# Input projection by seven products: the order of GpSimd's stream sum and of VectorE's first weight sums

**Profile.** How to read it: one execution, slowest core, us unless ns; L and a number is a source line. 1 busy time by engine, 2 the same in 40 slices (tenths; PEclk the granted TensorE clock), 3 DMA queues, 4 the chain that set the end, 5 groups by cost and what they waited for, 6 DMA issues and landing times.

```text
span 2211.1 us, 33023 instructions
## 1 busy us (share of the span) xinstructions
PE 2158.2 (98%) x12331; PEld 1838.0 (83%) x12331; DVE 1501.2 (68%) x2224; ACT 943.4 (43%) x1882; POOL 1188.1 (54%) x582
## 2 busy tenths in 40 slices
PE   6999999999999999999999999999999999999997
PEld 4788888877899988897887898888897887888885
DVE  6834777554666692897746677677996728777676
ACT  3254663011556610644743555412545725455311
POOL 4747403776477677745016644577653037444673
PEclk9999999999999999999999999999999999999999
DMA  8322102522133333232002222322221012222221
GB/s 324 151 77 90 55 30 86 190 86 96 58 115 115 110 140 136 78 115 77 1 14 83 96 100 92 115 95 92 99 92 62 1 39 86 93 89 115 95 95 57
DMA packets 32776, 206.78 MB, mean 94 GB/s; under 512 B 4080, under 2 KB 4336, under 8 KB 11632
## 3 DMA queue, kind: packets, MB, share of 16 engines
q1 hardware_dynamic: 32192, 200.27, 24.7%
q10 hardware_dynamic: 432, 4.46, 0.5%
HBM read 202.61 MB, written 2.10 MB: 93 GB/s over the span
## 4 chain that ended last, share of the span: by engine, by line
PE 88%; DVE 6%; DMA 1%; issue 1%; ACT 1%; DVEq 1%; POOL 0%; SPq 0%; ACTq 0%; POOLq 0%
PE PS L1118 18%; PE PS L1120 18%; PE PS L1119 18%; PE PS L1560 5%; PE PS L1572 5%; PE PS L1375 3%; PE PS L1373 3%; PE PS L1374 3%; PE PS L1586 3%; PE PS L1449 2%; PE PS L1451 2%; PE PS L1450 2%; PE PS L1248 1%; PE PS L1251 1%; PE PS L1250 1%
## 5 line engine op out<-in xcount | busy, mean ns | idle before, releaser
L665 POOL TENSOR_TENSOR w_hi<-raw,zero_c 128x512 fp32r<-128x512 f32 (+1 forms) x135 | 281.6, 2104 | 544.5 <-PE PS L1120 543.1
L669 POOL TENSOR_TENSOR w_lo<-raw,w_hi 128x512 fp32r<-128x512 f32 (+1 forms) x135 | 366.0, 2730 | 5.8
L1118 PE MATMUL PS<-b_hi,w_hi 128*128 128x512 f32 x528 | 209.8, 397 | 1.0 <-POOL w_lo L888 1.0
L1119 PE MATMUL PS<-b_lo,w_hi 128*128 128x512 f32 x528 | 209.3, 396 | 0.0
L1120 PE MATMUL PS<-b_hi,w_lo 128*128 128x512 f32 x528 | 209.3, 396 | 0.0
L3288 DVE TENSOR_TENSOR b_lo<-a_all,b_hi 128x512 fp32r<-128x512 f32 x44 | 162.6, 3733 | 49.3 <-ACT b_hi L2446 49.3
L1118 PE MATMUL PS<-f_hi,w_hi 128*128 128x512 f32 x448 | 177.6, 396 | 0.7 <-DVE f_lo L2590 0.7
L1120 PE MATMUL PS<-f_hi,w_lo 128*128 128x512 f32 x448 | 177.6, 396 | 0.0
L1119 PE MATMUL PS<-f_lo,w_hi 128*128 128x512 f32 x448 | 177.6, 396 | 0.0
L1118 PEld LDWEIGHTS PS<-b_hi,w_hi 128*128 128x128 f32 x528 | 99.4, 188 | 25.6 <-POOL w_lo L888 1.2
L688 POOL TENSOR_TENSOR w_lo<-raw,w_hi 128x512 fp32r<-128x512 f32 x48 | 70.9, 1477 | 92.3 <-ACT w_hi L2438 92.3
(11 more groups left out here) (570 smaller groups left out, 6815.9 us busy)
## 6 DMA issues: line engine op xcount, KB each, us to landing
raw<-slabs_dram SPq DMA_DIRECT2D x161, 1024.0 KB, 4.8
aux<-ada_dram SPq DMA_DIRECT2D x18, 512.0 KB, 5.3
ada_first<-ada_dram SPq DMA_DIRECT2D x11, 512.0 KB, 14.0
cmpw<-cmpw_dram ACTq DMA_DIRECT2D x2, 2048.0 KB, 11.5
ada_late<-ada_dram SPq DMA_DIRECT2D x8, 512.0 KB, 3.3
ada_last<-ada_dram SPq DMA_DIRECT2D x8, 512.0 KB, 5.5
xT<-xT_dram SPq DMA_DIRECT2D x1, 2048.0 KB, 9.2
out_dram<-t SPq DMA_DIRECT2D x4, 512.0 KB, 2.7
```

The lines of the kernel that those rows point to most:

```text
L665: high = nc.gpsimd.tensor_tensor(w_hi[:, slot, c], raw[:, slot, c], zero[:, 0:c.stop - c.start], ALU.add)
L669: low = nc.gpsimd.tensor_tensor(w_lo[:, slot, c], raw[:, slot, c], w_hi[:, slot, c].bitcast(f32), ALU.subtract)
L1118: nc.tensor.matmul(out, a_hi_, b_hi_, start=start, stop=False)
L1119: nc.tensor.matmul(out, a_hi_, b_lo_, start=False, stop=False)
```

**Starting point.**

- time, median of 3 runs: 2214.2 us (2213.72 to 2215.6)
- the profiled execution's own time: 2212.91 us, span 2211.1 us, granted clock 0.995
- busy share of the span: TensorE 98%, VectorE 68%, GpSimd 54%, ScalarE 43%
- first of the two layers: M1 of chunk 1 starts: 917.58 us
- TensorE idle in 917 to 985 us: 2.6 us for GpSimd's low part, 2.0 us for VectorE's
- second layer: M1 of chunk 1 starts: 1567.44 us
- TensorE idle in 1567 to 1640 us: 1.9 us for GpSimd's low part, 3.5 us for VectorE's
- granted clock of 941 to 953 us: 0.86 (1.00 in the stretches beside it)

**Reference program.**

```python
h = rms_norm_2(x, g_mix)       # x: 512 x 1024
z = h @ w_in_2[layer]          # 1024 x 3072, six chunks of 512 columns
```

**Change tried.** GpSimd's stream sum for M7 moves from ahead of its first two weight low parts (M1 and M2 of chunk 1) to behind them. VectorE makes S1 and S2 of chunk 1 before it takes its two banks of chunk 0, not after. No instruction is added or removed.

```diff
@@ input_low (GpSimd)
                 x3 = in_sums[FORM["M7"]]
                 pool.wait_ge(in_formed, KD * (ct.layer + 1))
-                nc.gpsimd.tensor_tensor(x3[:], in_form[:, 4:8, 256:512], in_form[:, 0:4, 256:512], ALU.subtract
-                                        ).then_inc(xt_pool, 1)
...
                     low(n, "M2").then_inc(op_pool_low, 1)
                     if n == 0:
+                        nc.gpsimd.tensor_tensor(x3[:], in_form[:, 4:8, 256:512], in_form[:, 0:4, 256:512], ALU.subtract
+                                                ).then_inc(xt_pool, 1)
                         pool.wait_ge(xt_hi, 4 * ct.layer + 4)
@@ the layer's loop (VectorE)
+                first_sums(0)
                 dve.wait_ge(slab_used, ct.base + 2)
                 for tt in (2, 3):
                     V.tensor_scalar(z2[:, 0, tt, :], PS[:, tt, :], tok[:, tt:tt + 1], None, ALU.mult)
-                first_sums(0)
                 dve.wait_ge(xt_hi, 4 * layer + 3)
```

**Predicted.** The prediction took TensorE to bound the kernel, waiting for slabs requested when VectorE ends S3 of chunk 1. 2214.2 us plus 1.0 to 2.2 us for both layers gave about 2215.4 us, range 2212.2 to 2217.6.

**Effect.** Change in run time: +0.15%.

The changed kernel takes 2217.41 us (median of 20 runs, 2214.84 to 2221.09) against 2213.70 us for the kernel before in 20 runs (2210.66 to 2217.09). The ratio is 1.0015, 95% interval 1.0009 to 1.0022, which is 3.3 us slower (2.0 to 4.9 us); the two medians lie 3.7 us apart. The profiled execution has a span of 2215.5 us and a granted clock of 0.996, against 2211.1 us and 0.995.

What follows compares the result with a forecast made beforehand.

Steps and rivals of the forecast that it cites:

- the two exclude one another: VectorE and GpSimd, both working from SBUF: one waits out the other's instruction, as S1 ending 1.10 us after GpSimd's L747.
- VectorE's early stream sums freed: VectorE's early stream sums, no longer beside GpSimd's sum, end near 910.8 us, 2 us sooner.
- the sum then holds up the low part of the M5 stream: GpSimd's moved sum, at about 914.5 to 916.8 us, delays that low part to near 917.9 us (917.56 before).
- The prediction's rival: Freed early sums carry through, S3 ends about 1.1 us sooner per layer, M4 on time: 2212.0 us; no chance of its own.
- Two endings for S3: VectorE ends S3 of chunk 1 near 928.2 us, or near 928.8 us if GpSimd gets the memory before S1.
- TensorE's late start of M4: TensorE starts M4 some 0.4 us late, as GpSimd's low part of M4 ends near 923.7 us (923.2 before).
- the wait that the prediction named: TensorE's 2.65 us wait ahead of M2 of chunk 2, which was to absorb the M4 delay.
- The step that was short: Slabs and M2 of chunk 2 come 0.5 to 1.1 us later per layer, twice: 1.0 to 2.2 us added.
- its start: The time of the kernel before that the forecast adds to: 2214.2 us.
- the forecast range: Whole kernel: 2212.2 to 2217.6 us around the predicted 2215.4 us.

**Why the prediction was right, and where its sum was short.**

**The main cause.** The kernel is slower because S3 of chunk 1, the sum whose end lets the next weight slabs be requested, comes 0.7 to 1.2 us later in each of the two layers, and TensorE, which multiplies in a fixed order, waits for what those slabs feed. S3 of the changed kernel ends 23.11 and 22.61 us after ScalarE's high part of M1 starts, against 21.93 and 21.92 us, and M2 of chunk 2 starts 0.78 and 0.69 us later, 1.47 us in sum (1.27 us in a second trace). In the kernel before, with VectorE's take of chunk 0 (its scaled copy out of PSUM) done once more just ahead of S3, nothing before S3 moved and S3 was 1.51 us late; M2 of chunk 2 then came 1.39 and 1.81 us later and the kernel took 3.8 us longer (1.8 to 5.8 us).

**What makes S3 late: VectorE and GpSimd shut each other out.** The prediction read from the trace of before that the two exclude one another while both work from SBUF, each for a whole instruction. It holds in every trace: where two such instructions of 1024 columns met in chunks 1 and 2, VectorE's ended 1.07 to 1.10 us after GpSimd's, or GpSimd's 2.24 to 2.27 us after VectorE's. In the changed kernel the low part of the M5 stream starts at 916.43 us, while GpSimd's moved stream sum runs until 918.49, and ends at 919.57, 1.08 us later; the same instruction takes 1.23 us where GpSimd is idle. The Trainium skill, on the page "SBUF — State Buffer", section "Who interferes with whom", says that a VectorE instruction with two SBUF inputs contends with a GpSimd instruction that reads SBUF, and that issue order decides who blocks. This case agrees: with VectorE's order changed alone, S1, VectorE's first weight sum of chunk 1, has two inputs in SBUF, was issued 0.69 us behind GpSimd's instruction, took 3.25 us and ended 1.09 us after it, and S2, the second sum, with one input in PSUM, took 1.23 us while GpSimd was at work. Where the two records start within 0.01 us of each other, their order no longer tells who wins, as said below.

**Whose end decides.** In every trace but that with S3 made late, S3 ends 3.4 us after VectorE's low part of the M6 stream, and that ends 1.08 us after GpSimd's low part of M4 if VectorE comes to it in time. In its new place the stream sum ends later, so ScalarE's rounding of the M7 stream comes 1.0 us later, and GpSimd's low part of M4 behind it ended 0.57 and 0.69 us later (0.87 and 0.72 us in a second trace). S3 was 0.69 us late in the second layer and 0.85 and 0.72 us in the second trace, which is this delay. Only in the first layer of the first trace, with S3 1.18 us late, did VectorE come too late to meet GpSimd there, since it had lost S1 and still had the take ahead of it.

**The stream sum's new place.** The prediction had VectorE's early stream sums freed, about 2 us sooner, and the gain lost because the sum then holds up the low part of the M5 stream, which was to end at 917.9 us against 917.56. Counted from M1 it ended at 12.16 us against 11.83, which is 917.89 us in the times of the trace before. Right to 0.1 us. With the stream sum moved alone S3 was 0.65 and 0.70 us late. The prediction's rival, in which the freed early sums carry through and S3 ends 1.1 us sooner, was seen only in part, and only with the stream sum cut to 16 columns.

**The sums ahead of the take.** The take of chunk 0 reads PSUM and isn't blocked by GpSimd, so in the kernel before it ran while GpSimd held S1 off. With VectorE's order changed alone, S1 was issued 1.6 us sooner and ended at the same 15.19 us from M1, and the take's 1.4 us came behind it. VectorE thus reached its low part of the M6 stream only after GpSimd's low part of M4 was done, which won back 0.7 us of wait there: S3 0.62 us late in both layers, the kernel 2.4 us slower (0.4 to 4.4 us). The order does no harm where VectorE reaches that place before GpSimd is done: with the stream sum cut to 16 columns, the M7 stream made from another sum and all else as in the changed kernel, GpSimd's low part of M4 ended 0.64 and 0.60 us sooner than before, S3 came 0.65 and 0.60 us sooner, and the kernel took 2213.06 us against 2213.97. So the two moves don't add up: alone they made S3 0.65 to 0.70 us and 0.62 us late, together 0.69 to 1.18 us.

**Two endings for S3.** The prediction gave 928.2 us if VectorE gets the memory for S1 and 928.8 us if GpSimd does. Both happened in one trace: from M1, 22.61 us in the second layer (928.34 in the times of the trace before) and 23.11 us in the first (928.84). The two instructions were issued within 0.01 us of each other, and either can win. The tie has a reason: both hang on the end of the moved stream sum at 918.49 us, VectorE's S1 by the low part of the M5 stream (until 919.57), GpSimd's low part of the M7 stream by ScalarE's rounding of it (918.52 to 919.58).

**TensorE's late start of M4.** It was to be some 0.4 us late and to be taken up by the wait ahead of M2 of chunk 2. TensorE waited 0.28 us ahead of M4 in the first layer and 0.39 us in the second (0.58 and 0.43 us in a second trace), and no trace shows a cost of that lateness. In the run made to test it, it wasn't the wait that the prediction named that took it up, but an earlier one. With TensorE held about 1 us at M4 in the kernel before, the 0.8 us of wait ahead of M3 vanished, TensorE was ready for M2 of chunk 2 within 0.02 us of before, and the kernel took 2214.84 us against 2213.87, within the noise. M2 of chunk 2 itself came 0.40 and 0.01 us later; the 0.40 us go back to a slab that landed 0.9 us later after its request, for a reason that the trace doesn't show. In the changed kernel TensorE was ready for M2 of chunk 2 as before in the first layer (36.09 us from M1 against 36.11). In the second it was ready 0.69 us late, by VectorE's late low part for M3, and the wait of 1.87 us didn't grow.

**The step that was short is the sum.** The prediction had 1.0 to 2.2 us for the two layers, from 2214.2 us to about 2215.4 us; the kernel before has 2213.70 us in 20 runs, so its start was 0.5 us high. The traces give 1.47 and 1.27 us for the two stretches, well within. The timed difference was 3.3 us (2.0 to 4.9 us) in 20 runs, and 2.2 us (0.2 to 4.2 us) when the same kernel was timed again; the median of 2217.41 us lies only 0.2 us inside the forecast range, which is in part luck. Of the first trace's 4.4 us, 2.9 us are lag outside the two stretches, 1.68 us of them before the first projection, where no instruction is changed; in the second trace this part is 0.3 us. The runs of the kernel before themselves spread over 6.4 us. Whether 0.5 us or more of the loss is real beyond the mechanism shown, as the first interval says, or chance, stays open.

**What to carry to other kernels.**

When an instruction is moved off one neighbour, ask which instruction of the other engine it now stands beside: in these traces VectorE work on two SBUF operands and GpSimd work on SBUF never overlap, so moving a GpSimd sum only chooses whom it blocks. VectorE work that reads PSUM is what can run beside GpSimd, and it is best kept where GpSimd is busy. And find the last of the instructions that gate a load: here its end, not any busy share, sets the time.

**What the runs showed of the hardware that I had not expected.**

- The winner of the memory isn't fixed by the program. In the changed kernel VectorE's S1 and GpSimd's low part of the M7 stream were both issued at 1570.81 us in one layer and VectorE won (1.23 and 3.49 us); 0.01 us apart in the other, GpSimd won (2.41 us, and 3.49 us for S1). In a second trace GpSimd's was issued 0.01 us ahead and VectorE won (3.50 and 1.24 us). The end of S3 moves by 0.5 us with it.
- Where both have work without a gap, the two engines take turns, an instruction each: VectorE's three stream sums in the kernel before took 1.91, 3.25 and 3.26 us, and GpSimd's three instructions beside them 3.39 us and, in two, 6.75 us, where the same kinds take 1.23 and 2.4 us alone.
- A short instruction can have a long record. GpSimd's subtraction cut to 16 columns has one of 1.22 us (914.05 to 915.27), but it ended 0.08 us behind a VectorE instruction that held the memory until 915.19. The 3.40 us of the whole sum hold 1.1 us of such a wait too (915.09 to 918.49, VectorE until 916.22).
- The slabs' transfer took 7.51 us in the changed kernel and 7.90 us before, for the same bytes, and the first of the two slabs landed 5.0 to 5.9 us after its request in the first layer, so a lag in the request and the lag at M2 of chunk 2 differ by up to 0.4 us.
